# Contiguous weight layouts and an SBUF order by time of death in a two-layer decoder trunk

## The edit

1. The host lays out `gdn_w_in` as 48 tiles and `sc_w_in` as 64 tiles of 128 x 1024 numbers, so that a partition's row of a weight tile is 4 KB in one piece, and `wbg` and the two convolutions' weights with one piece for each partition. `gcw` and `scw` each become one load.
2. `dtb` and `eA` hold 16 numbers for each partition; VectorE repeats them 16 times by its access pattern.
3. POOL issues `wbg` and the eight `gw` loads after the identity and ahead of the other constants.
4. The recurrence's tiles are allocated in another order. Behind `yT` lie now: a pad of 1 KB, then `xt0` to `xt2` over `CT`, `KT` and `Esel` (dead when the last decay row is made, `a_gr`), `xt3`, `wq[0]` and `wq[1]` over `Qb` (dead after the last inverse, `d_uv`), `wq[2]` over `VU0`. y quarter 2 lies over `qkm`, `kdec`, `kg`, `qd`.
5. SyncE loads x tiles 0 to 3, `wq[0]` and `wq[1]` after the y store of step 29. After the last y store it issues y quarters 1 to 3, `wq[2]` and `scw`.
6. POOL's first `sc_w` loads wait for y quarters 1 to 3 instead of for `wo`.

```diff
-    gwin_d = dt("gdn_w_in", [D, GDN_PROJ])
-    gcw_d = dt("gdn_conv_w", [4, 4096])
+    gwin_d = dt("gdn_w_tiles", [48, 128, D])
+    gwbg_d = dt("gdn_w_bg", [128, 256])
+    gcw_d = dt("gdn_conv_w", [128, 128])
-    swin_d = dt("sc_w_in", [D, 8192])
-    scw_d = dt("sc_conv_w", [3, 2048])
+    swin_d = dt("sc_w_tiles", [64, 128, D])
+    scw_d = dt("sc_conv_w", [128, 48])
...
-        dtb, eA = qf[:, 2304:2560], qf[:, 2560:2816]
+        dtb, eA = qf[:, 2304:2320], qf[:, 2320:2336]
...
         yT = sb("yT", [128, 16, T], BF16)
+        sb("pad2", [128, 256])
...
-            dve_done(dve.tensor_tensor(out=c16(Y[:, 256:512]), in0=pbg[:, :, 16:32], in1=c16(dtb), op=ALU.add))
+            dve_done(dve.tensor_tensor(out=c16(Y[:, 256:512]), in0=pbg[:, :, 16:32], in1=dtb.unsqueeze(1).to_broadcast([128, 16, 16]), op=ALU.add))
...
-            pool.dma_start(out=gw[:, r], in_=gsrc[:, :, c:c + 128]).then_inc(s_gw[r], 16)
+            pool.dma_start(out=gw[:, r], in_=gsrc[col(q, r) // 128]).then_inc(s_gw[r], 16)
...
-            pool.wait_ge(w_in[0][3], 16)
+            for nb in range(1, 4):
+                pool.wait_ge(y_in[nb], 16)
             for n in range(NSW):
                 pool_scw(pool, n)
...
         def gpsimd_program(pool):
-            pool_consts(pool)
-            pool.dma_start(out=wbg[:], in_=gsrc[:, :, 6144:6176]).then_inc(s_wbg, 16)
+            pool_first(pool)
+            pool.dma_start(out=wbg[:], in_=gwbg_d.rearrange("p (kc c) -> p kc c", c=32)).then_inc(s_wbg, 16)
             for r in range(8):
                 pool_weights(pool, 0, r)
+            pool_consts(pool)
             pool_wz(pool, 0)
...
-                    for k in range(4):
-                        sp.dma_start(out=gcw[:, k, :], in_=gcw_d[k].rearrange("(j p) -> p j", p=128), allow_slow_non_contiguous=True).then_inc(s_cdma, 16)
-                    sp.dma_start(out=dtb, in_=bass.AP(gdtb_d.tensor, 0, [[0, 128], [0, 16], [1, 16]])).then_inc(s_cdma, 16)
-                    sp.dma_start(out=eA, in_=bass.AP(galog_d.tensor, 0, [[0, 128], [0, 16], [1, 16]])).then_inc(s_cdma, 16)
+                    sp.dma_start(out=gcw[:].rearrange("p k j -> p (k j)"), in_=gcw_d).then_inc(s_cdma, 16)
+                    sp.dma_start(out=dtb, in_=gdtb_d[0].partition_broadcast(128)).then_inc(s_cdma, 16)
+                    sp.dma_start(out=eA, in_=galog_d[0].partition_broadcast(128)).then_inc(s_cdma, 16)
...
+                if s == 29:
+                    sp.wait_ge(a_gr, NSTEP)
+                    for t in range(3):
+                        sp_xt_load(sp, 0, x_d, t)
+                    sp.wait_ge(d_uv, 6 * NSTEP)
+                    sp.wait_ge(i_uv, 6 * NSTEP)
+                    sp.dma_start(out=wq[0][:], in_=post_d[0].partition_broadcast(128)).then_inc(s_wq[0], 16)
+                    sp.dma_start(out=wq[1][:], in_=pre_d[1].partition_broadcast(128)).then_inc(s_wq[1], 16)
+                    sp_xt_load(sp, 0, x_d, 3)
             for i in range(2):
                 sp.wait_ge(y_st[i], 16 * (NSTEP // 2))
             sp.wait_ge(o_oa, 2 * NSTEP)
-            sp_xt_load(sp, 0, x_d, 0)
-            sp_y_in(sp, 1)
-            sp.dma_start(out=wq[0][:], in_=post_d[0].partition_broadcast(128)).then_inc(s_wq[0], 16)
-            sp.dma_start(out=wq[1][:], in_=pre_d[1].partition_broadcast(128)).then_inc(s_wq[1], 16)
-            for t in range(1, NXT):
-                sp_xt_load(sp, 0, x_d, t)
+            for nb in range(1, 4):
+                sp_y_in(sp, nb)
             sp.dma_start(out=wq[2][:], in_=post_d[1].partition_broadcast(128)).then_inc(s_wq[2], 16)
-            sp_y_in(sp, 2)
-            sp_y_in(sp, 3)
-            for k in range(3):
-                sp.dma_start(out=scw[:, k, :], in_=scw_d[k].rearrange("(j p) -> p j", p=128), allow_slow_non_contiguous=True).then_inc(scw_in, 16)
+            sp.dma_start(out=scw[:].rearrange("p k j -> p (k j)"), in_=scw_d).then_inc(scw_in, 16)
```

More of the change, by code:

```diff
@@ L16 @@
 EPS = 1e-6
-GDN_PROJ = 6176
 NSTEP = 32
@@ L45, in build_program @@
     y_d = nc.dram_tensor("y_scratch", [16, 128, T], BF16, kind="Internal").ap()
-    gsrc = gwin_d.rearrange("(kc p) n -> p kc n", p=128)
-    ssrc = swin_d.rearrange("(kc p) (ty j c) -> p kc ty j c", p=128, ty=4, c=128)
+    gsrc = gwin_d.rearrange("n p (kc c) -> n p kc c", c=128)
+    ssrc = swin_d.rearrange("n p (kc c) -> n p kc c", c=128)
     with ExitStack() as st:
@@ L83, in build_program @@
         b8 = lambda n: gb_(n, [128, 8, 128], BF16)
-        Dp = gb_("g_D", [128, 8, 128])
-        grow = gb_("g_grow", [128, 8, 128])
-        AT = b8("g_AT")
         qkm = [b8(f"g_qkm{i}") for i in range(2)]
@@ L90, in build_program @@
         qd = [b8(f"g_qd{i}") for i in range(2)]
+        Dp = gb_("g_D", [128, 8, 128])
+        grow = gb_("g_grow", [128, 8, 128])
+        AT = b8("g_AT")
         N0 = b8("g_N0")
+        r0b = gb_("g_r0", [128, 4, 128], BF16)
+        xv = [gb_(f"g_x{i}", [128, 4, 128], BF16) for i in range(2)]
+        Sbf = [gb_(f"g_Sbf{i}", [128, 4, 128], BF16) for i in range(2)]
+        CT = gb_("g_CT", [128, T], BF16)
+        KT = gb_("g_KT", [128, T], BF16)
+        Esel = gb_("g_Esel", [128, 16, 128], BF16)
+        Qb = gb_("g_Q", [128, 6, 8, 128], BF16)
         VU = [gb_(f"g_VU{i}", [128, 2, 8, 128], BF16) for i in range(2)]
-        Qb = gb_("g_Q", [128, 6, 8, 128], BF16)
         wz = gb_("g_wz", [128, 4, 8, 128], BF16)
         halo = gb_("g_halo", [128, 2, 4, 3])
-        r0b = gb_("g_r0", [128, 4, 128], BF16)
-        xv = [gb_(f"g_x{i}", [128, 4, 128], BF16) for i in range(2)]
         S = gb_("g_S", [128, 4, 128])
         Ssd = gb_("g_Ssd", [128, 4, 128])
-        Sbf = [gb_(f"g_Sbf{i}", [128, 4, 128], BF16) for i in range(2)]
         oa = [gb_(f"g_oa{i}", [128, 2, 4, 128]) for i in range(2)]
@@ L104, in build_program @@
         yst = [gb_(f"g_y{i}", [128, 4, 256], BF16) for i in range(2)]
-        CT = gb_("g_CT", [128, T], BF16)
-        KT = gb_("g_KT", [128, T], BF16)
-        Esel = gb_("g_Esel", [128, 16, 128], BF16)
         kd = gb_("g_kd", [128, 4, 16, 4])
@@ L624, in act_decay @@
         def act_decay(act):
-            act.wait_ge(s_cdma, 16 * 7)
+            act.wait_ge(s_cdma, 16 * 4)
             act.activation(out=eA, in_=eA, func=AF.Exp).then_inc(s_bgact, 1)
@@ L874, in dve_decay @@
             dve.wait_ge(s_dve, dve_n[0])
-            dve.scalar_tensor_tensor(out=graw, in0=SP[:, 256:512], scalar=-1.0, in1=eA, op0=ALU.mult, op1=ALU.mult).then_inc(s_bgdve, 1)
+            dve.scalar_tensor_tensor(out=c16(graw), in0=c16(SP[:, 256:512]), scalar=-1.0, in1=eA.unsqueeze(1).to_broadcast([128, 16, 16]), op0=ALU.mult, op1=ALU.mult).then_inc(s_bgdve, 1)
             dve.wait_ge(s_bgmm, 2)
@@ L1113, in pool_sel, with pool_first @@
             return pool.affine_select(out=out, in_=in_, pattern=pat, compare_op=op, fill=fill, base=base, channel_multiplier=cm)
-        def pool_consts(pool):
+        def pool_first(pool):
             pool.memset(onesF[:], 1.0)
@@ L1119, in pool_consts @@
             pool_sel(pool, ident[:], ident[:], [[-1, 128]], ALU.is_equal, 0.0, 0, 1).then_inc(s_const, 1)
+        def pool_consts(pool):
             pool_sel(pool, Tri[:], onesF[:], [[1, 128]], ALU.is_ge, 0.0, 0, -1)
@@ L1150, in pool_weights @@
                 pool.wait_ge(j_mm, 4 * (8 * q - 2 + r // 4) + r % 4 + 1)
-            c = col(q, r)
-            pool.dma_start(out=gw[:, r], in_=gsrc[:, :, c:c + 128]).then_inc(s_gw[r], 16)
+            pool.dma_start(out=gw[:, r], in_=gsrc[col(q, r) // 128]).then_inc(s_gw[r], 16)
         def pool_wz(pool, q):
@@ L1157, in pool_wz @@
             for h in range(4):
-                c = 4096 + (4 * q + h) * 128
-                pool.dma_start(out=wz[:, h], in_=gsrc[:, :, c:c + 128]).then_inc(s_wz, 16)
+                pool.dma_start(out=wz[:, h], in_=gsrc[32 + 4 * q + h]).then_inc(s_wz, 16)
         def pool_halo(pool, k, pr):
@@ L1261, in pool_scw @@
                 pool.wait_ge(c_mm, 4 * ((n - NSW) // 4 + 1))
-            pool.dma_start(out=sw[n % NSW][:], in_=ssrc[:, :, ty, j, :]).then_inc(c_w[n % NSW], 16)
+            pool.dma_start(out=sw[n % NSW][:], in_=ssrc[16 * ty + j]).then_inc(c_w[n % NSW], 16)
         def pool_mixer0_out(pool):
@@ L1275, in pool_sc @@
         def pool_sc(pool):
-            pool.wait_ge(scw_in, 48)
+            pool.wait_ge(scw_in, 16)
             pool.wait_ge(x1_st[0], 16 * (NT // 2))
@@ L1390, in _in_maps @@
     f = lambda a: np.ascontiguousarray(np.asarray(a, dtype=np.float32))
+    tiles = lambda w, c: f(np.asarray(w).reshape(8, 128, -1, c).transpose(2, 1, 0, 3)).reshape(-1, 128, 8 * c)
+    gwin = np.asarray(inputs["gdn_w_in"][0])
+    chan = lambda w: f(np.asarray(w).reshape(w.shape[0], -1, 128).transpose(2, 0, 1)).reshape(128, -1)
     shared = {
@@ L1393, in _in_maps @@
         "post_norm_w": f(inputs["post_norm_w"]),
-        "gdn_w_in": f(inputs["gdn_w_in"][0]),
-        "gdn_conv_w": f(inputs["gdn_conv_w"][0]),
+        "gdn_w_tiles": tiles(gwin[:, :6144], 128),
```

(6 more changed lines are left out.)

## What the kernel has to compute

```
# layer 0, gated DeltaNet; h = rms_norm(x, pre_norm_w[0])
q, k, v, z, b_logit, a_logit = split(h @ gdn_w_in)        # 1024 x 6176
q, k, v = silu(causal_conv4(q, k, v)); q, k l2-normalised
beta = sigmoid(b_logit); g = -exp(A_log) * softplus(a_logit + dt_bias)
o = chunked gated delta rule, 16 value heads of 128       # a recurrence over the tokens
y = (rms_norm(o, norm_w) * silu(z)) @ gdn_w_out           # 2048 x 1024
x = x + rms_norm(y, post_norm_w[0])
# layer 1, gated short convolution; h = rms_norm(x, pre_norm_w[1])
u, B, C, z = split(h @ sc_w_in)                           # 1024 x 8192
y = (silu(z) * B * causal_conv3(C * u)) @ sc_w_out        # 2048 x 1024
x = x + rms_norm(y, post_norm_w[1])
```

## Baseline

| | us |
|---|---|
| median of 3 timed runs (1986.14 to 1992.16) | 1986.82 |
| profiled execution, time | 1970.16 |
| profiled execution, span of the slowest core (core 6) | 1968.6 |
| TensorE busy | 1578.3 (80%) |
| VectorE busy | 1190.2 (60%) |
| ScalarE busy | 968.1 (49%) |
| POOL busy | 665.0 (34%) |

### Its profile

One profiled execution on the slowest core, in us unless ns is written; L12 is line 12 of the kernel. 1 busy time (PEld: TensorE's weight loads), 2 busy tenths in 40 slices (PEclk: granted clock), 3 DMA queues, 4 the chain that ended last, 5 costly groups with the idle time before them and its releaser, 6 DMA issues.

```text
span 1968.6 us, 36761 instructions; the slowest of 8 cores (1945.5 to 1968.6 us)
## 1 busy us (share of the span) xinstructions
PE 1578.3 (80%) x13012; PEld 890.4 (45%) x13012; DVE 1190.2 (60%) x1483; ACT 968.1 (49%) x1455; POOL 665.0 (34%) x718
## 2 busy tenths in 40 slices
PE   0046788887878887888887776549999999999998
PEld 0033555555545454545555554224444444444443
DVE  1146888888888888888888853125434343344333
ACT  1157677777777777777767654224411111111111
POOL 8002135344444353443433343300043444433200
PEclk9988999999999999999999977779999999999999
DMA  4830004002022020220200070885233655443143
GB/s 57 119 79 1 2 7 49 13 12 28 12 28 34 7 34 7 34 28 12 33 7 12 7 140 12 193 133 172 96 31 35 65 54 49 51 41 44 47 157 118
DMA packets 186081, 101.34 MB, mean 51 GB/s; under 512 B 146480, under 2 KB 171056, under 8 KB 185904
## 3 DMA queue, kind: packets, MB, share of 16 engines
q0 software_dynamic: 121744, 37.82, 19.7%
q1 hardware_dynamic: 64160, 61.18, 10.8%
HBM read 111.63 MB, written 25.17 MB: 69 GB/s over the span
## 4 chain that ended last, share of the span: by engine, by line
PE 55%; issue 14%; ACT 11%; DVE 10%; SPq 5%; DMA 3%; DVEq 0%; ACTq 0%; POOL 0%; POOLq 0%
PE psum L569 23%; PE psum L543 9%; DVE g_t L894 4%; PE psum L444 4%; PE psum L287 4%; DMA xstream<-x 2%; PE psum L338 2%; PE psum L408 2%; SPq L1353 2%; ACT L706 2%; DVE g_Q L965 2%; ACT g_VU L712 2%; ACT g_ra L706 2%; PE psum L341 1%; PE psum L329 1%
## 5 line engine op out<-in xcount | busy, mean ns | idle before, releaser
L569 PE MATMUL psum<-hT,sc_w 128*128 128x512 bf16 x2048 | 445.4, 381 | 3.3 <-ACT hT L792 3.3
L894 DVE SCALAR_TENSOR_TENSOR g_t<-g_craw,gcw,g_t 128x512 f32<-128x512 f32 x384 | 309.3, 807 | 17.8 <-ACT g_t L649 9.3
L569 PEld LDWEIGHTS psum<-hT,sc_w 128*128 128x128 bf16 x2048 | 200.6, 98 | 247.3 <-issue 8.6
L287 PE MATMUL psum<-hT,g_w 128*128 128x512 bf16 x1024 | 256.2, 386 | 5.5 <-DVE g_VU L861 5.0
L543 PE MATMUL psum<-wo,yT 128*128 128x512 bf16 x1024 | 228.5, 385 | 21.0 <-DVE o_tmp L1050 21.0
L977 DVE TENSOR_TENSOR g_VU<-g_VU,psum 128x1024 bf16<-128x1024 bf16 x160 | 195.4, 1221 | 53.5 <-PE psum L341 52.9
L811 ACT COPY o_tmp<-psum 128x512 f32<-128x512 f32 x64 | 37.4, 585 | 371.9 <-PE psum L569 371.9
L543 PEld LDWEIGHTS psum<-wo,yT 128*128 128x128 bf16 x1024 | 100.9, 99 | 143.2 <-issue 28.8
L338 PE MATMUL psum<-g_VU,g_Q 128*128 128x64 bf16 x1536 | 78.0, 194 | 101.0 <-DVE g_Q L965 74.8
L1081 DVE TENSOR_TENSOR sc_cu<-psum,o_tmp 128x512 f32<-128x512 f32 x64 | 44.3, 692 | 177.6 <-ACT o_tmp L811 177.6
L965 DVE TENSOR_TENSOR g_Q<-psum,maskL 128x512 bf16<-128x512 f32 x160 | 110.2, 689 | 59.4 <-PE psum L329 56.1
(11 more groups left out here) (165 smaller groups left out, 2983.5 us busy)
## 6 DMA issues: line engine op xcount, KB each, us to landing
sc_w<-sc_w_in POOLq DMA_DIRECT2D x64, 256.0 KB, 10.9
xstream<-x SPq DMA_DIRECT2D x16, 512.0 KB, 6.8
g_w<-gdn_w_in POOLq DMA_DIRECT2D x32, 256.0 KB, 7.0
y_scratch<-g_y SPq DMA_DIRECT2D x32, 256.0 KB, 2.4
yT<-y_scratch SPq DMA_DIRECT2D x4, 2048.0 KB, 22.3
xt<-x SPq DMA_DIRECT2D x16, 512.0 KB, 4.5
x_scratch<-xt SPq DMA_DIRECT2D x16, 512.0 KB, 5.3
xt<-x_scratch SPq DMA_DIRECT2D x16, 512.0 KB, 3.5
```

The source lines that it names most:

```text
L287: i = pe.matmul(bank(n % 2), lhsT=gw[:, r, kc, :], rhs=hT[:, kc, nb * 512:(nb + 1) * 512], start=(kc == 0), stop=(kc == 7))
L569: i = pe.matmul(bank(SCB[m % 2][ty]), lhsT=sw[(4 * j + ty) % NSW][:, kc, :], rhs=hT[:, kc, nb * 512:(nb + 1) * 512], start=(kc == 0), stop ...
L894: i = dve.scalar_tensor_tensor(out=t1[:, e, :], in0=craw[:, e, kk:kk + 512], scalar=gcw[:, kk, j:j + 1], in1=t1[:, e, :], op0=ALU.mult, op ...
```

## Expected

Waits on DMAs at the start and between the layers were taken as the removable bound. Gains of 60 (start), 0 (recurrence) and 49 us (tail), 109 in all, off the timed 1986.8 gave 1877 us, own range 1867 to 1887.

## On the chip

The edit saved 5.4% of the run time.

The changed kernel takes 1880.1 and 1881.7 us, 0.946 of the kernel before (95% interval 0.943 to 0.949). The forecast was 1877. Its profile took 1880.1 us against 1970.2: 90 us less, where I had summed 109. So the number stood, and two terms under it did not.

The account below looks back on a forecast made before the run.

Parts of the forecast that it names:

- the two stalls: The waits on DMAs at the start (67.67 us for an x tile) and between the layers (norm weights, x tile).
- The start: Up to the norm's end: constants no longer hold SyncE, norm ends at 63 us; gain 60 us (40 to 66).
- the lock's term: Start: POOL's long constants hold VectorE's norm steps; 5.5 us taken, between bounds of 0 and 10 us.
- 22 us, which I take for tile 4: Start: the fifth x tile, issued near 12 us and landing at about 19, is taken up at 22 us.
- DMA as the next bound: Start: x and weight loads need 50 us of engine time, done at 52 us against the norm's 63.
- The recurrence: Between norm and first output tile: larger reload packets, new addresses and early loads change nothing; 0, +-3 us.
- Rival D: Recurrence: the new SBUF order slows operations in each of 33 steps; 2009 us at 4 us a step; chance 0.01.
- The tail: Between the layers: both stalls go, save 3 us for late x tiles; gain 49 us (40 to 52).
- Rival B: Tail: the stall moves to x1's stores behind the y loads, 12 to 15 us come back; 1888 us; chance 0.12.
- rival C: Timed runs' 16.7 us above the profile lie in the same DMA stalls and go too; 1860 us; chance 0.13.
- Rival E: Start: the constants still come late, start gain nil, tail gain 21; 1966 us; chance 0.02.
- Rival A: Start: x and weight loads race for the DMA engines, norm ends near 83 us; 1898 us; chance 0.12.

Follow-up runs that it names:

- e4: The changed kernel with wbg and the eight g_w loads issued behind POOL's constants again; 0.942 of the kernel before.
- e9: The changed kernel with layer 0's weights back in the old layout (runs of 512 bytes), still issued early; profiled execution 1874.6 us, no ratio.
- after: The changed kernel itself, with the whole change; 1880.1 and 1881.7 us, 0.946 of the kernel before.
- e10: e4 with the weights behind the seventh norm tile and POOL's long constants behind the whole norm; 0.945 of the kernel before.
- e6: The changed kernel with POOL's first twelve sc_w loads held back until output tile 8 is done; 0.943 of the kernel before.
- e1: The kernel before with the small constants alone in one piece per partition (dt_bias and A_log 16 wide); 0.958 of the kernel before.
- e2: The kernel before with the weights alone as contiguous tiles; 0.997 of the kernel before.
- e3: The kernel before with the new SBUF order, SyncE's order of the tail and sc_w's wait on y alone; 0.990 of the kernel before.
- e11: The changed kernel with sc_w's first loads after output tile 8 and y quarters 2 and 3 behind x1 stores 1 and 4; 0.943 of the kernel before.
- e12: e10 and e11 in one kernel; 1871.1 to 1873.7 us, 0.942 of the kernel before.

## Afterwards

### Why the prediction was right, and where it was not

The prediction had named its own test: it is wrong if the two stalls go and the span does not fall by 95 to 125 us. The span fell by 90.0, so by that test the sum failed, though the forecast of 1877 us was met within 5.

**The start (60 us; 52 came).** SyncE free by 10 us: it was at 9.4. The fifth x tile issued near 12: 11.85. Twelve tiles from its read to the last copy: 40.8 us with the lock's term, 40.2 measured. The step that failed is "22 us, which I take for tile 4": it was read at 30.59, 8.6 late. I had its landing at 6.8 us and wrote that the third and fourth tiles may be late "as the weights now compete", and gave that no microsecond; it took 18.7. e4 (21.90) and e9 (19.88) put it back near 22. The engine-time sum of the "DMA as the next bound" part (52 against 63 us) was no guard: the whole stretch had time to spare, while one tile in it came 12 us late.

The lock's term of 5.5 us was 2.4 in after, because the x waits had put most steps off POOL's long operations; in e4, without these waits, it was 9.4. In e4's rows the longest step ends at 30.38 + 4.75, 1.09 us behind POOL's operation, 29.19 + 4.85. The Trainium skill, page "SBUF — State Buffer", section "Who interferes with whom", says that a VectorE instruction with two SBUF inputs contends with a GpSimd one that reads SBUF, for a whole instruction; the trace agrees (9.4 us in e4, near the end of 10 us that I had for it), and e10 shows that the hold follows the constants wherever they run.

**The recurrence (0).** 1107.3 and 1107.8 us. Rival D is refuted: new SBUF addresses changed nothing.

**The tail (49 us; 38 came).** The third output tile starts 14.7 us behind the first, predicted 14.5; its gap is 0.95. The step that failed is x tile 4, "at about 1270" (39.6 us behind the first output tile): it came 48.9 behind. The y loads held SyncE for less than I said (the store left 29.8 us behind the first output tile), but store and load took 8.9 and 10.3 us, 19.2 instead of the 6.8 that I had allowed. So TensorE waited 11.5 us and not 3, and the output tile behind the stall took 9.46 instead of 7.07: 8.5 + 2.4 = 10.9 of the missing 11.3. The 6.8 us had 4.8 for the load and 2 for the store, whose own row was 7.33 us; with it the sum is 12.1 us, and the rest is the traffic beside it. Rival B came true in mechanism and size: it gave 12 to 15 of the 52 us back, and 52.3 - 38.0 = 14.3 came back. It had put them down to the y loads. In e6 the first store leaves as late as in after, but the sc_w loads are out of its way, and of the 7.9 to 12.2 us of wait over the cores 3.0 to 5.3 are left: the larger part is sc_w's.

**The 16.7 us (rival C).** This went as well. The timed runs of the kernel before spread over 1968 to 1998 us, those of after over 5. e1 ties that to the constants' pieces: with short constants 1904.0 to 1906.8, while e2 and e3, which keep the piecewise ones, spread over 1964 to 1991 and 1954 to 1982. The cores of e2's profile show it inside one execution: four have a start 12 to 18 us longer than the other four, with A_log landing that much later, and their tails are no longer (152.4 to 156.9 against 154.5 to 159.7). So the timed gain is the 90 us of the profiles and some 15 more, which most likely lie in such a start on some cores; no profile of the kernel before shows one, so this part is inferred. The forecast of 1877 came from a sum 19 us too large for the profile and a timed gap that I left standing: two misses that cancel, which is luck.

Rival E (the constants still come late) is refuted by 1.28 and 0.95 us on SyncE. Rival A (a DMA race at the start) was there, at 8 us and not at 20.

**Left open.** Why a queue of small packets gets fewer through beside wide ones. On core 6, where it holds nothing else, the counts of the two queues are nearly even: 956 beside 1036, 368 beside 368. The Trainium skill, page "DMA: Bandwidth & Descriptors", section "Queues, rings and completion order", says that each DMA engine takes the queue rows in turn and drains a whole packet of descriptors from one before it switches; the even counts agree with turns, and a turn beside a wider packet took longer. But that is not all: from 60 to 70 us core 0 of e2_tiles moved 519 small packets with no weight packet beside them, where core 0 of the kernel before moved 897 beside 941. What slows the small packets of some cores, and the stores of some cores in the tail (e11 and e12), was not tried; nor was the change with only its `sc_w` tiles left narrow.

### What to carry to other kernels

Count the pieces of small constants, not their bytes: two broadcasts written out 16 times cost 43 us, because they stood in the queue ahead of the input. When a stall goes, price the next transfer by rows with the new neighbours in them: a store with the issue of the load behind it took 5.6 us alone and 11 to 13 beside wide software loads. Look at every core before two close versions are ranked: the tail of one kernel differed by 10 us between its cores. Wide packets are no gain in themselves (0.997); move them to where nobody waits beside them, and look what the thing that they displace will then hold.

### What the runs showed of the hardware

- In 10 us (60 to 70) the hardware queue of core 6 moved 956 packets of 64 bytes beside 1036 software packets of 256 bytes (before) and 368 beside 368 of 2 KB (e2_tiles). With almost none beside them (40 to 50) it moved 940 and 1019; cores 0 and 1 of e2_tiles moved 531.
- x tiles waited 18.1 us beside eight weight loads in 2 KB packets (after) and 6.2 us beside the same loads in 256-byte packets (e9).
- VectorE's steps of 0.42 to 1.28 us took up to 5.07 us beside POOL operations of 4 to 5 us (5.07 in e9, 4.75 in e4, 4.50 in e10).
- A DMA issue on SyncE takes longer behind large loads: one load of 24 KB took 15.65 us to issue right behind two y quarters (e1), and 0.43 in after, where another issue of 7.98 us lay between.
